# Two groups of tokens share the first loop over depth in the key projection of a hybrid decoder layer

### What does this kernel compute?

```python
mod = (c @ w_mod[l] + b_mod[l])[:, None, :]
shift, scale, gate = jnp.split(mod.astype(jnp.float32), 3, axis=-1)
h = (_standardize(x) * (1.0 + scale) + shift).astype(dt)      # x: (1, 2048, 1024)
proj = h @ w_in[l]
(q_a, k_a, v_a, z_a, q_b, f_b, i_b, z_b,
 pre_c, post_c, u_c, z_c, g_a, g_b, g_c) = jnp.split(proj, splits, axis=-1)
# stick-breaking attention on q_a, k_a, v_a; HGRN2 recurrence on q_b, f_b, i_b; a short convolution;
# each branch is gated and projected, the three are merged by sigmoid gates, then one output projection
r = alpha * x.astype(jnp.float32) + (1.0 + gate) * y
x = (_standardize(r) * ln_g[l] + ln_b[l]).astype(dt)
```

### Which lines change?

The second group of tokens gets its own x buffer. Its x is loaded after the fourth block of `w_mod`, and its statistics are taken after the second step of the modulation. TensorE runs one loop of ten steps: the next transpose of group 0, four key blocks of group 0 at depth k, one transpose of group 1, and two key blocks of group 1 at depth k-2; six blocks are open in six banks of PSUM. For these two groups ScalarE evicts the whole h into `low` and then makes the high part from it, and GpSimd alone subtracts it for the low part; VectorE has no step in it. ScalarE goes through these 16 modulations before the first `take`, and the statistics of groups 2 and 3 follow the takes of blocks 3 and 9. The load of x for group 2 waits for the last transpose of group 0.

```diff
+
+
+TOGETHER = 2
+BEHIND = 2
+FIRST_KEYS = 6
+TURNS = [(0, 0)]
+for step in range(KD + BEHIND):
+    TURNS += [(0, step + 1)] if step + 1 < KD else []
+    TURNS += [(1, step - BEHIND + 1)] if 0 <= step - BEHIND + 1 < KD else []
+TURNS += [(c, k) for c in range(TOGETHER, NC) for k in range(KD)]
+STATISTICS_AT = {3: 2, 9: 3}
...
-        hp_hi = sb("hp_hi", [P, KD, PRE_T], F32R)
-        hp_lo = sb("hp_lo", [P, KD, PRE_T], F32R)
+        LAST_AT, LAST_W = CHUNKS[LAST_PRE]
+        hp_hi = sb("hp_hi", [P, KD, LAST_AT], F32R)
+        hp_lo = sb("hp_lo", [P, KD, LAST_AT], F32R)
...
+
+        with nc.sbuf_tensor("a_x1", [P, 4, D], F32) as x1:
+            pass
+        hl_hi, hl_lo = sb("hl_hi", [P, KD, LAST_W], F32R), sb("hl_lo", [P, KD, LAST_W], F32R)
...
         def by_act(c):
 
-            return group(c)[::2] if c else group(c)
+            return group(c)[::2] if c >= TOGETHER else group(c)
...
+        def x_tile(t):
+
+            return (x1 if t // 4 == 1 else xt)[:, t % 4, :]
+
         def turn_bank(m):
 
-            return (tp + st_ps)[m % 4]
+            return tp[m % 2] if m < TOGETHER * KD else (tp + st_ps)[m % 4]
...
+        def bank(n):
+
+            return (acc + st_ps)[n] if n < FIRST_KEYS else acc[(n - FIRST_KEYS) % NACC]
+
+        def bank_before(n):
+
+            return n - FIRST_KEYS if n < FIRST_KEYS + NACC else n - NACC
 
         def h(part, c, k):
...
             def load_x(c):
 
-                after(sp, turned, KD * c)
+                if c >= TOGETHER:
+                    sp.wait_ge(turned, TURNS.index((0 if c == TOGETHER else c - 1, KD - 1)) + 1)
                 for t in group(c):
-                    sp.dma_start(xt[:, t % 4, :], x[t * P:(t + 1) * P, :]).then_inc(x_loaded[t % 4], 16)
+                    sp.dma_start(x_tile(t), x[t * P:(t + 1) * P, :]).then_inc(x_loaded[t % 4], 16)
...
                 load_mod(m)
                 if m == 1:
                     load_piece(0)
-                if m == 2:
                     load_piece(1)
+                if m == 3:
+                    load_x(1)
                 if m == 7:
                     load_piece(2)
                     load_piece(3)
-            for c in range(1, LAST_PRE + 1):
+            for c in range(TOGETHER, LAST_PRE + 1):
                 load_x(c)
...
             def turn_x(c, k):
-                m = KD * c + k
+                m = TURNS.index((c, k))
                 if k == 0:
                     pe.wait_ge(xhat_done, 4 * min(c, LAST_PRE) + 4)
-                after(pe, h_part, m - 3)
+                if m == TOGETHER * KD:
+                    pe.wait_ge(low_taken, FIRST_KEYS)
+                after(pe, h_part, m - 1 if m < TOGETHER * KD + 2 else m - 3)
                 for i, t in enumerate(tiles(c)):
-                    mm = nc.tensor.transpose(turn_bank(m)[:, i * P:(i + 1) * P], xt[:, t % 4, k * P:(k + 1) * P], ident[:])
+                    mm = nc.tensor.transpose(turn_bank(m)[:, i * P:(i + 1) * P], x_tile(t)[:, k * P:(k + 1) * P], ident[:])
                 mm.then_inc(turned, 1)
...
+                    mm = three_passes(nc, bank(n)[:, 0:UW], wk(0, u)[:, k, :], wk(1, u)[:, k, :],
+                                      h_tile(0, c, k), h_tile(1, c, k), start, stop, weights_first=False)
+                if k == KD - 1:
+                    mm.then_inc(acc_done, 1)
+
+            pe.wait_ge(ident_made, 2)
+            turn_x(0, 0)
+            for i in range(KD + BEHIND):
+                if i + 1 < KD:
+                    turn_x(0, i + 1)
+                if i < KD:
+                    for n in range(WB):
+                        product(n, i)
+                if 0 <= i - BEHIND + 1 < KD:
+                    turn_x(1, i - BEHIND + 1)
+                if i >= BEHIND:
+                    for n in range(WB, FIRST_KEYS):
+                        product(n, i - BEHIND)
+            keys = states = 0
+            for n in range(FIRST_KEYS, NPROD):
+                kind, u, b, c = PRODUCTS[n]
+                bank_free(n)
                 for k in range(KD):
...
-            products(range(WB), lambda k: (0, k + 4) if k < 4 else None)
-            for k in range(4):
-                turn_x(1, k)
-            products(range(WB, WB + 2), lambda k: (1, k + 4) if k < 4 else None)
-            keys = states = 0
-            for n in range(WB + 2, NPROD):
-                kind, u, b, c = PRODUCTS[n]
-                products([n], (lambda k: (TURN_IN[n], k)) if n in TURN_IN else None)
+                    if n in TURN_IN:
+                        turn_x(TURN_IN[n], k)
+                    product(n, k)
...
             def modulate(c, k):
-                m = KD * c + k
+                m = TURNS.index((c, k))
                 if c == 0:
                     act.wait_ge(mod_ready, k + 1)
                 act.wait_ge(turned, m + 1)
-                nc.scalar.activation(h(0, c, k), turn_bank(m)[:, 0:CHUNKS[c][1]], ACT.Identity, scale=mod[:, 1, k:k + 1],
-                                     bias=mod[:, 0, k:k + 1]).then_inc(h_hi_done, 1)
+                if c < TOGETHER:
+                    after(act, h_lo_done, m - 1)
+                    nc.scalar.activation(low[m % 2], turn_bank(m)[:], ACT.Identity, scale=mod[:, 1, k:k + 1],
+                                         bias=mod[:, 0, k:k + 1]).then_inc(h_part, 1)
+                    act.wait_ge(h_part, m + 1)
+                    nc.scalar.activation(h(0, c, k), low[m % 2], ACT.Copy).then_inc(h_hi_done, 1)
+                else:
+                    nc.scalar.activation(h(0, c, k), turn_bank(m)[:, 0:CHUNKS[c][1]], ACT.Identity, scale=mod[:, 1, k:k + 1],
+                                         bias=mod[:, 0, k:k + 1]).then_inc(h_hi_done, 1)
...
-            for k in range(KD):
-                modulate(0, k)
-                if k == 2:
+            for c, k in TURNS[:TOGETHER * KD]:
+                modulate(c, k)
+                if (c, k) == (0, 1):
+                    roots(1)
+                    normalise(1)
+                if (c, k) == (0, 3):
                     split(2)
                     split(3)
-            roots(1)
-            normalise(1)
             keys = 0
             for n in range(NPROD):
                 kind, u, b, c = PRODUCTS[n]
-                if n == 2:
-                    for k in range(KD):
-                        modulate(1, k)
-                        if k in (1, 2):
-                            store(k - 1)
                 if n in MODULATE_AT:
                     for k in range(KD):
                         modulate(MODULATE_AT[n], k)
-                if n == WB:
-                    roots(2)
-                    normalise(2)
                 if n == N_KEYS + 2:
                     lower_bound()
                 take(n)
-                if n > 2:
+                if n:
                     store(n - 1)
-                if kind == "k" and b == 0 and 1 < c < LAST_PRE:
-                    roots(c + 1)
-                    normalise(c + 1)
+                if n in STATISTICS_AT:
+                    roots(STATISTICS_AT[n])
+                    normalise(STATISTICS_AT[n])
...
-            for k in range(KD):
-                if k + 1 < KD:
-                    modulation(k + 1)
-                low_part(0, k)
-                if k == 2:
-                    split(2)
+            modulation(1)
             statistics(1)
             invert(1)
+            for k in range(2, KD):
+                modulation(k)
+                if k == 3:
+                    split(2)
             for n in range(NPROD):
                 kind, u, b, c = PRODUCTS[n]
-                if n == 2:
-                    for k in range(KD):
-                        low_part(1, k)
-                if n == WB:
-                    statistics(2)
-                    invert(2)
                 if n == N_KEYS + 2:
                     lower_bound()
                 if n in MODULATE_AT:
                     for k in range(KD):
                         low_part(MODULATE_AT[n], k)
                 if kind in "kv":
-                    if kind == "k" and b == 0 and 1 < c < LAST_PRE:
-                        statistics(c + 1)
-                        invert(c + 1)
                     take_low(n)
+                    if n in STATISTICS_AT:
+                        statistics(STATISTICS_AT[n])
+                        invert(STATISTICS_AT[n])
...
             def add_shift(c, k):
-                m = KD * c + k
+                m = TURNS.index((c, k))
+                if c < TOGETHER:
+                    pool.wait_ge(h_hi_done, m + 1)
+                    nc.gpsimd.tensor_tensor(h(1, c, k), low[m % 2], h(0, c, k).bitcast(F32), ALU.subtract).then_inc(h_lo_done, 1)
+                    return
...
-            for k in range(KD):
-                add_shift(0, k)
-                if k == 3:
+            for c, k in TURNS[:TOGETHER * KD]:
+                add_shift(c, k)
+                if (c, k) == (0, 3):
                     split(3)
-            for k in range(KD):
```

(57 more changed lines are left out.)

### What does the profiler show before the change?

How to read it: one execution, slowest core, us unless ns; L and a number is a source line. 1 busy time by engine, 2 the same in 40 slices (tenths; PEclk the granted TensorE clock), 3 DMA queues, 4 the chain that set the end, 5 groups by cost and what they waited for, 6 DMA issues and landing times. The chain is left out here.

```text
span 896.4 us, 13511 instructions; the slowest of 8 cores (874.1 to 896.4 us)
## 1 busy us (share of the span) xinstructions
PE 771.5 (86%) x5456; PEld 718.9 (80%) x5456; DVE 490.1 (55%) x702; ACT 318.9 (36%) x513; POOL 286.4 (32%) x225
## 2 busy tenths in 40 slices
PE   1688779889999989999999899878788888888985
PEld 1457569889999889988998898777788787777875
DVE  5776544133424320134001696378898998897477
ACT  3314424221212121212113322435576565664442
POOL 0342203110102120112005755243666564867021
PEclk9989798999999999999999989899999999999998
DMA  8765463674522010010104445837554565632581
GB/s 268 220 193 158 103 174 63 165 218 158 161 95 83 1 59 1 15 46 1 59 1 137 124 112 149 232 95 198 156 140 134 149 163 145 153 105 69 174 250 47
DMA packets 52845, 111.52 MB, mean 124 GB/s; under 512 B 4912, under 2 KB 26416, under 8 KB 51760
## 3 DMA queue, kind: packets, MB, share of 16 engines
q1 hardware_dynamic: 38960, 90.74, 35.9%
q10 hardware_dynamic: 13824, 19.93, 7.6%
HBM read 89.68 MB, written 18.87 MB: 121 GB/s over the span
## 5 line engine op out<-in xcount | busy, mean ns | idle before, releaser
L76 POOL TENSOR_TENSOR w_lo<-w_raw,w_hi 128x1024 fp32r<-128x1024 f32 x38 | 99.7, 2623 | 248.5 <-ACT w_hi L70 248.4
L84 PE MATMUL a_acc<-w_hi,a_hp_hi 128*128 128x256 f32 x448 | 129.6, 289 | 2.3 <-DVE a_ev L594 2.3
L84 PE MATMUL a_acc<-w_hi,a_hp_lo 128*128 128x256 f32 x448 | 127.5, 285 | 0.0
L84 PE MATMUL a_acc<-w_lo,a_hp_hi 128*128 128x256 f32 x448 | 127.5, 285 | 0.0
L70 ACT ACTIVATE w_hi<-w_raw 128x1024 fp32r<-128x1024 f32 x86 | 90.0, 1058 | 98.7 <-DMA w_raw<-in_w_all 82.3
L1758 POOL TENSOR_TENSOR c_hit<-c_hit,c_left 128x512 f32<-128x512 f32 (+1 forms) x64 | 85.3, 1338 | 76.5 <-DVE c_left L1627 76.5
L84 PE MATMUL a_acc<-a_hp_hi,w_hi 128*128 128x512 f32 (+1 forms) x256 | 102.0, 398 | 5.9 <-POOL a_hp_lo L705 5.9
L84 PE MATMUL a_acc<-a_hp_lo,w_hi 128*128 128x512 f32 (+1 forms) x256 | 97.2, 380 | 0.0
L84 PE MATMUL a_acc<-a_hp_hi,w_lo 128*128 128x512 f32 (+1 forms) x256 | 97.0, 379 | 0.0
L76 DVE TENSOR_TENSOR w_lo<-w_raw,w_hi 128x1024 fp32r<-128x1024 f32 x48 | 72.3, 1505 | 35.0 <-ACT w_hi L70 34.7
L84 PEld LDWEIGHTS a_acc<-w_hi,a_hp_hi 128*128 128x128 f32 x448 | 85.6, 191 | 2.5 <-DVE a_ev L594 2.5
(11 more groups left out here) (241 smaller groups left out, 1840.5 us busy)
## 6 DMA issues: line engine op xcount, KB each, us to landing
w_raw<-in_w_all SPq DMA_DIRECT2D x86, 512.0 KB, 5.0
a_arena<-in_x SPq DMA_DIRECT2D x16, 512.0 KB, 7.9
values<-a_ev ACTq DMA_DIRECT2D x32, 256.0 KB, 2.3
keys<-a_ev ACTq DMA_DIRECT2D x24, 256.0 KB, 4.3
a_ev<-in_w_mod SPq DMA_DIRECT2D x11, 512.0 KB, 7.5
a_arena<-in_w_mod SPq DMA_DIRECT2D x8, 512.0 KB, 5.2
k_hl<-keys SPq DMA_DIRECT2D x8, 512.0 KB, 8.6
c_k_hl<-keys SPq DMA_DIRECT2D x8, 512.0 KB, 8.5
```

What stands on the lines that cost most here:

```text
L76: return engine.tensor_tensor(w["lo"][unit % 2][:, cols], w["raw"][place][:], w["hi"][unit % 2][:, cols].bitcast(F32), ALU.subtract)
L84: mm = nc.tensor.matmul(out, a, b, start=start and n == 0, stop=stop and n == 2)
```

### How fast was the old version?

| | |
|---|---|
| time, median of 3 | 895.28 us (890.13 to 898.11) |
| span of the profiled execution, slowest core | 896.4 us (cores 874.1 to 896.4) |
| TensorE busy, whole span | 771.5 us, 86% |
| TensorE busy in 0 to 30 us | 4.76 us |
| TensorE busy in 30 to 70 us | 30.48 us |
| TensorE busy in 90 to 100 us | 3.32 us |
| transposes of group 1, first one | 70.21 us |
| DMA, 16 transfers of x, issue to landing | 7.9 us (median) |

### Faster or slower?

The edit cost 1.5% of the run time.

The kernel after took 907.0 us (median of 4 runs, 905.34 to 908.83), the kernel before 896.69 us in the same comparison (895.28 without its run of 923.34). The ratio is 1.015, 95% interval 1.0092 to 1.0208: slower. On two other chips it was 1.020 (1.0151 to 1.0249) and 1.0217 (1.0164 to 1.0269). Medians of the kernel before run from 884 to 895 us by chip, so runs of different chips are compared here as ratios, or by traces. "The median core" is the median of the eight cores' spans in a run, and of several runs their median.

The account below looks back on a forecast made before the run. It took TensorE to be bound by what feeds and empties it, not matmuls. Delays up to the fourth group's transposes sum to +12.5 us, of which later stores may absorb one or two: 906 us, 889 to 917 in 8 of 10 cases.

Parts of the forecast that it names:

- What bounds the kernel here: In the first 135 us TensorE is held less by matmuls than by what feeds and empties it.
- The shared loop ends near 77 us: With 16 transposes and two key blocks moved in, the first loop ends near 77 us; sixth block before near 86.7.
- TensorE's lead: Time TensorE gains by filling its gaps in the first loop: 9.7 us.
- The move of 2 MiB of x ahead of the modulation weights: x goes ahead of twelve modulation weights: 7.9 us, part hidden; last eviction from 59.7 to about 65, first take about 74.
- Key blocks 0 to 3 need two store rounds of 5.1 us: After the first take, blocks 0 to 3 with their low halves last to 85.5 us.
- 9 us of statistics up to the transposes: After blocks 0 to 3, the third group's statistics take about 9 us up to its transposes.
- one more round: A store round for block 5 before the third group's first transpose, at about 101 to 102 us instead of 99.0.
- Two more rounds, 10 us, between the groups: Fourth group's statistics stand after block 9, not 7: its transposes come at 145 to 147 us instead of 133.3.
- +12.5: The sum of the predicted delays up to the fourth group's transposes, in us.
- The chain of stores that follows may absorb one or two: Behind the fourth group's transposes, the stores may take back one or two us of the delay.
- The way to the other side: Stores land in about half the time after the weights, third group's x waits ready, most of TensorE's lead is kept: 882 us.

### Why was the prediction right?

**The main cause** of the loss is where the statistics of the fourth group to be transposed (tokens 1536 to 1791) now stand in the order of VectorE and ScalarE: behind the low half of key block 9 instead of block 7. A take is ScalarE emptying a finished block out of PSUM; each take in between waits for a store, so the group's first transposes begin 40.6 us after those of the group before, not 31.9 (medians of the cores), and TensorE idles 14.9 us there instead of 5.6. Putting those statistics late in the kernel before, with nothing else of the change, took 896.53 us where that kernel takes 884.34 on the same chip, a ratio of 1.0145; the whole change measured 1.015 in the first comparison and 1.020 and 1.0217 on two more chips.

It is not the whole loss. Putting the statistics early in the changed kernel brought the distance back from 40.7 to 31.0 us and the median core from 894.5 to 886.6 us, where the kernel before has 874.0 on that chip: 8 of 20 us. The slowest core's time fell only from 903.2 to 898.7. The other part is a wait of the same kind one group earlier: the statistics of the third group stand behind two rounds of stores. On another chip the median core was at 884.2 us with early statistics alone, at 886.6 with four more buffers for the key blocks alone, and at 874.7 with both, against 874.8 in the kernel before. With both waits gone nothing of the loss is left; how the rest of it divides between them was not measured on one chip.

**The forecast of 906 us against 907.0.** Point by point:

- *What bounds the kernel here: not matmuls but what feeds and empties TensorE.* Held. In the changed kernel TensorE does nothing at all from 90 to 100 us, with a DMA share of 0.26, and after the stretch the delay is passed on whole: 11.6 us at the fourth group, 11.6 us at the later blocks.
- *The shared loop ends near 77 us.* It ended at 81.6, and TensorE's lead was 5 us, not 9.7. The move of 2 MiB of x ahead of the modulation weights was sized at 7.9 us with part of it hidden, to 65 us; the modulation of the first group's last depth step came at 67.43 instead of 59.71, 7.7 us later, so next to nothing was hidden. From there to the first take were 11.0 us instead of 9, which put it at 78.4 instead of 74.
- *Key blocks 0 to 3 need two store rounds of 5.1 us (a round is from one take to the next that waits for its store), then 9 us of statistics up to the transposes, then one more round.* The two rounds took 5.3 and 4.1 us (takes at 79.0, 84.30 and 88.37, the first of these being the second half of the pair at 78.43). From the end of block 3's low half at 89.6 to the transpose at 101.5 took 11.9 us instead of about 16: the last round hid behind the statistics, since block 3's store was issued at 96.28 and left a wait of only 0.89 us at block 5. So two terms were wrong by 4 us each, in opposite directions, and their sum, 101 to 102 us, was met at 101.51. That agreement is luck.
- *Two more rounds, 10 us, between the groups.* Held: takes at 123.64, 127.86 and 133.43 us, 9.8 us. The fourth group began at 143.72, forecast 145 to 147; sum +10.4 us instead of +12.5.
- *The chain of stores that follows may absorb one or two.* It absorbed nothing in that comparison, which made up for the 2 us above. On the two other chips the change cost 18 and 19 us, where it cost 12 here (907.0 less 895.28); on one of them the profiles show the third group 8.9 us late. So the nearness of 906 to 907.0 also owes to the chip.
- *The way to the other side: stores land faster, and TensorE's lead is kept.* Key stores did land faster, 3.2 us instead of 4.3 in the median, but the waits that count are behind a load of x (10.92 us), and these did not shrink. With four more buffers for the key blocks and the early statistics together the kernel took 883.66 us, level with the kernel before (ratio 0.9997), so the loss could be taken back, but not by the change as it stands, and the 882 us forecast for this way, a gain of 13, is not shown: the lead of the loop was not seen in the time.

What stays open is how late the third group comes. In the first comparison the third group was 2.5 us late, on another chip 8.9 us. Four more buffers brought its first transposes to 92.5 us, where two buffers had 100.7 on the same chip (with the early statistics) and 100.9 to 103.6 in the three profiles of the changed kernel (medians of the cores), which shows that the stores hold it. With blocks 0 and 1 taken 7 us earlier, inside the loop, the third group's transposes came at 105.7 us instead of 100.9 in the one profile there is, whose execution took 921.8 us where the time measured is 907.49; the first store there took 11.3 us, issued 7 us behind 2 MiB of x. A round is not a fixed 5 us.

The row for the stores of full key blocks in the changed kernel, from the page's list of DMA issues (KB each, median us to landing):

```profile
keys<-a_ev ACTq DMA_DIRECT2D x24, 256.0 KB, 3.2
```

This goes with a sentence of the Trainium skill, "DMA: Bandwidth & Descriptors", section "Issuing engines are not separate DMA queues": DMAs started by different engines run on the same 16 DMA engines and interleave. By it, the stores of ScalarE's queue are not shielded from the x that SyncE's queue loads, and the trace agrees: a take waits 10.92 us for the store issued just as x is being loaded, 3.62 us for the next one.

### What carries over to other kernels?

Where an in-order engine serves both the emptying of buffers and the preparation of the next group, count how many buffer waits stand ahead of the preparation; moving it by two blocks put the next group 8 to 10 us later and cost 12 us of time in the kernel before, on engines that were 37% (ScalarE) and 53% (VectorE) busy in the kernel after. A gap filled on the busiest engine is worth nothing if the next thing it needs is timed by another engine: look for the next wait before counting the gain. And two waits in series have to be removed together: each of two edits alone still stood at ratios of 1.0146 and 1.0139, and both together reached 0.9997. And where the slowest of eight cores is the metric, look at the median core too: it showed 8 us of an edit of which the metric showed 4.5.

### What did the runs show of the hardware that was not expected?

A subtraction of 128x512 on GpSimd took 1.3 us when VectorE was quiet and 2.0 to 2.3 us when VectorE was multiplying modulation weights, and one of VectorE's own instructions took 2.22 us in the same stretch instead of 1.22. The one that was already running when the subtraction began (58.10) kept its 1.23 us. GpSimd, then VectorE, in the kernel after:

```profile
56.80 1.29 POOL L742 TENSOR_TENSOR a_hp_lo<-a_low,a_hp_hi 128x512 fp32r<-128x512 f32 x1
58.47 2.00 POOL L742 TENSOR_TENSOR a_hp_lo<-state,a_hp_hi 128x512 fp32r<-128x512 f32 x1 [0.39 <-ACT a_hp_hi L455]
```

```profile
58.10 1.23 DVE L583 SCALAR_TENSOR_TENSOR a_ev<-a_ev,gate 128x1024 f32<-128x1024 f32 x1 [1.24 <-DMA a_ev<-in_w_mod]
...
59.33 2.22 DVE L583 SCALAR_TENSOR_TENSOR a_ev<-a_ev,gate 128x1024 f32<-128x1024 f32 x1
```

The Trainium skill, "GPSIMD Engine Reference", section "8. Key points", says that GpSimd shares its SBUF interfaces with VectorE and contends with VectorE instructions that have two SBUF inputs. The instruction at L583 has two such inputs, and the trace agrees, on both sides. No experiment isolated what it costs. It does not explain the loss: the edits that took the loss back left it as it was.

After an idle stretch of 14.3 us TensorE restarted at the lower of its two levels, 1.2 GHz: 0.43 us from one 512-column matmul to the next (102.82 to 103.25 us), where it had been 0.23 before it stopped; the windows of those idle stretches give a granted clock of 0.54 and 0.57. It was back at 0.23 us a little over 3 us after the restart (104.69 to 104.92). Its first two steps over depth took 2.2 and 1.5 us where the next take 1.1; behind the hole of 14.9 us three steps took 1.7 us each where the next takes 0.9. So these holes cost 1.4 and 2.3 us more than their length.
